# Input norm stages dissolved into the projections around them, in a hybrid mLSTM / HGRN2 layer

**Profile.** How to read it: one execution, slowest core, us unless ns; L and a number is a source line. 1 busy time by engine, 2 the same in 40 slices (tenths; PEclk the granted TensorE clock), 3 DMA queues, 4 the chain that set the end, 5 groups by cost and what they waited for, 6 DMA issues and landing times.

```text
span 1346.6 us, 22314 instructions; the slowest of 8 cores (1335.4 to 1346.6 us)
## 1 busy us (share of the span) xinstructions
PE 971.1 (72%) x5354; PEld 515.9 (38%) x5354; DVE 691.8 (51%) x1610; ACT 541.9 (40%) x1168; POOL 360.0 (27%) x424
## 2 busy tenths in 40 slices
PE   4189888877677773963988787777746877777397
PEld 4144443433233331422445444444423443433143
DVE  0333555554256554145236666677443576777525
ACT  0345555554354331224554655545334332222023
POOL 2011322222204445000103333323330354444400
PEclk9999999998689885985998989888867888888599
DMA  2806211221332121843143324434234254222183
GB/s 72 198 0 96 46 33 32 43 37 21 53 53 48 32 36 33 182 154 119 39 86 79 68 65 95 96 84 94 33 97 69 84 141 99 79 79 83 62 194 141
DMA packets 78807, 106.36 MB, mean 79 GB/s; under 512 B 4731, under 2 KB 63739, under 8 KB 78558
## 3 DMA queue, kind: packets, MB, share of 16 engines
q0 software_dynamic: 16960, 39.85, 18.8%
q1 hardware_dynamic: 61726, 65.08, 15.5%
HBM read 117.78 MB, written 26.98 MB: 107 GB/s over the span
## 4 chain that ended last, share of the span: by engine, by line
PE 45%; DVE 17%; issue 15%; ACT 9%; DMA 7%; POOL 3%; DVEq 2%; POOLq 1%; ACTq 1%; SPq 0%
PE bank L605 19%; PE bank L774 7%; PE bank L651 4%; DMA s_xt<-x 3%; DVE s_AC L1504 2%; DMA s_woB<-w_out 2%; PE bank L700 2%; PE bank L637 2%; DVE s_t1t L1387 1%; PE bank L445 1%; DVE s_SG L1557 1%; POOL s_SQ L1788 1%; DVE s_CF L1334 1%; DVE s_st L1350 1%; DVE s_t1t L1392 1%
## 5 line engine op out<-in xcount | busy, mean ns | idle before, releaser
L605 PE MATMUL bank<-s_xnT,s_wr 128*128 128x384 bf16 (+1 forms) x1920 | 444.0, 386 | 77.1 <-ACT s_QS L960 25.9
L605 PEld LDWEIGHTS bank<-s_xnT,s_wr 128*128 128x128 bf16 x1920 | 192.8, 106 | 265.4 <-issue 153.4
L1037 ACT ACTIVATE s_Stt<-s_SG,s_Rt 128x128 f32<-128x128 f32 x120 | 48.2, 401 | 206.5 <-DVE s_SG L1557 193.7
L1741 POOL DMA_DIRECT2D s_wr<-w_seq x60 | 35.1, 587 | 218.9 <-PE bank L605 118.8
L1788 POOL TENSOR_TENSOR s_SQ<-s_Oh 128x384 bf16<-128x384 f32 (+1 forms) x40 | 38.5, 962 | 193.4 <-ACT s_Oh L1049 180.0
L1557 DVE SCALAR_TENSOR_TENSOR s_SG<-s_SG,s_Rt,bank 128x128 f32<-128x128 f32 x128 | 43.9, 343 | 74.0 <-PE bank L704 39.0
L895 ACT ACTIVATE s_Cd<-s_CF,s_DECb 128x257 bf16<-128x257 f32 x60 | 30.7, 512 | 113.7 <-DVE s_CF L1334 113.7
L1779 POOL TENSOR_TENSOR s_QMf<-s_QS,s_A 128x512 f32<-128x512 bf16 (+2 forms) x40 | 45.2, 1137 | 102.8 <-ACT s_Rt L991 89.3
L700 PE MATMUL bank<-s_Stt,s_QMf 128*128 128x128 f32 x240 | 59.6, 334 | 12.1 <-ACT s_Stt L1037 12.1
L1504 DVE TENSOR_TENSOR_SCAN s_AC<-s_msk,s_A 128x384 f32<-128x384 bf16 (+1 forms) x40 | 42.4, 1059 | 50.5 <-ACT s_A L978 50.4
L1172 ACT ACTIVATE s_junk<-s_Y 128x512 bf16<-128x512 f32 x34 | 21.4, 630 | 116.4 <-DVE s_Y L1691 116.4
(11 more groups left out here) (256 smaller groups left out, 2045.4 us busy)
## 6 DMA issues: line engine op xcount, KB each, us to landing
s_wr<-w_seq POOLq DMA_DIRECT2D x60, 512.0 KB, 6.2
s_xt<-x SPq DMA_DIRECT2D x17, 512.0 KB, 5.4
s_Y<-x SPq DMA_DIRECT2D x17, 512.0 KB, 13.8
y<-s_Y SPq DMA_DIRECT2D x17, 512.0 KB, 2.7
s_Sst<-sS SPq DMA_DIRECT2D x16, 512.0 KB, 5.1
sSo<-s_Sst SPq DMA_DIRECT2D x16, 512.0 KB, 4.2
s_Cst<-sC SPq DMA_DIRECT2D x16, 512.0 KB, 4.1
sCo<-s_Cst SPq DMA_DIRECT2D x16, 512.0 KB, 2.9
```

The source lines that it names most:

```text
L605: m = e.matmul(banks[b][:, 0:n], lhsT=wr[:, slot, k, :], rhs=xnT[:, k, c0:c0 + n], start=k == 0, stop=k == 7)
L1037: e.activation(func=AF.Copy, out=Stt[i % 2][:], in_=SG[:, h, :], scale=Rt[h % 2][:, i:i + 1]).then_inc(*a_tile.up(p, h, i, "St"))
```

**Starting point.**

| what | value |
|---|---|
| profiled execution, its own time | 1348.18 us |
| its span on the slowest core (core 7) | 1346.6 us |
| granted TensorE clock, all cores | 0.861 to 0.872 |
| busy share: TensorE, VectorE, ScalarE, GpSimd | 72%, 51%, 40%, 27% |
| chain that ended last: TensorE, VectorE, issue, ScalarE, DMA | 45%, 17%, 15%, 9%, 7% |
| add of the projection to Y (line 1691), mean | 692 ns |
| scaling of an x tile (line 1230) | 0.75 us |
| power of 128x3 elements on GpSimd (line 1871), mean | 935 ns |
| first instruction of output projection, pass 0 | 533.99 us |
| last matmuls of output projection, pass 0, end | 593.4 us |
| first f projection of pass 1 | 638.65 us |

**Reference program.**

```python
xn = rmsnorm(x, g_norm)                 # x: 2048 (prompt) or 8 (sample) tokens x 1024
xm, zm, om, fh, qh, ih, zh = split(xn @ w_in)        # 7 groups of 1024 columns
# mLSTM group: causal conv, SiLU, q, k, v per head (4 heads)
gates = concat(q, k, v) @ w_gate + b_gate            # q, k, v are linear in xc and xm
hm = mlstm(q, k, v, gates);  hm = (layernorm(hm) * sigmoid(om) + m_skip * xc) * silu(zm)
# HGRN2 group (8 heads): f from fh, q = silu(qh), v = ih
oh = rmsnorm(hgrn2(q, 1 - f, v, log f)) * silu(zh)
y = rmsnorm(x + concat(hm, oh) @ w_out, g_final)
```

**Modification.** The stages fold and norm and their three stage ends are gone (two norms, one fold). In pass 0 the x tiles are loaded first and normed at the head of the HGRN stage: four tiles, f projection of the first half, four tiles, f projection of the second half. The small constants are loaded by ScalarE's queue, and their computation comes behind the squares. The fold products come behind head 0 on TensorE. The tiles of pass 1 are normed in the output projection of pass 0: tiles 0 to 7 each behind one tile's first column half, tile 8 and the transposes of the conv rows behind the first two tiles of the second half. The root moves from ScalarE (ln, exp) to GpSimd (power of -0.5). The order of loads on the two DMA queues changes with it. Two of the PSUM banks, 6 and 7, serve the transposes. The HGRN tiles in SBUF are placed so that the x buffers share memory with tiles that are used later.

Cut to its core:

```diff
+                xtO = [sb("xtO%d" % i, [128, 1024], F32, s4) for i in range(3)]
+                xsbO = [sb("xsbO%d" % i, [128, 1024], BF16, s4) for i in range(2)]
...
+            with ExitStack() as sx:
+                xtH = [sb("xtH%d" % i, [128, 1024], F32, sx) for i in range(3)]
+                xsbH = [sb("xsbH%d" % i, [128, 1024], BF16, sx) for i in range(2)]
+                junkH = sb("junkH", [128, 1024], BF16, sx)
...
-        END = {"fold": 0, "norm0": 1, "hgrn0": 2, "mlstm0": 3, "fin0": 4, "norm1": 5, "hgrn1": 6, "mlstm1": 7, "fin1": 8}
+        END = {"hgrn0": 0, "mlstm0": 1, "fin0": 2, "hgrn1": 3, "mlstm1": 4, "fin1": 5}
...
-            def norm(p):
-                for i in range(tiles(p)):
-                    e.wait_ge(*v_norm.at(p, i, "xsb"))
-                    b = bank(("norm", p, i), v_norm, p, i, "xnT")
-                    for k in range(8):
-                        m = e.transpose(out=bbf(b)[:, k * 128:(k + 1) * 128], in_=xsb[i % 2][:, k * 128:(k + 1) * 128], identity=identb[:])
-                    m.then_inc(*p_norm.up(p, i))
...
+            def norm(p, i):
+                e.wait_ge(*v_norm.at(p, i, "xsb"))
+                b = hbank(ringX, ("norm", p, i), v_norm, p, i, "xnT")
+                for k in range(8):
+                    m = e.transpose(out=bbf(b)[:, k * 128:(k + 1) * 128], in_=xsb[p][i % 2][:, k * 128:(k + 1) * 128], identity=identb[:])
+                m.then_inc(*p_norm.up(p, i))
...
-                for kind in "fq":
-                    for u in range(nu):
-                        fqz(p, 0, kind, u)
+                for u in range(nu):
+                    if p == 0:
+                        for i in range(*units(p)[u][2:4]):
+                            norm(p, i)
+                        e.wait_ge(*v_norm.at(p, i, "xnT"))
+                    fqz(p, 0, "f", u)
+                for u in range(nu):
+                    fqz(p, 0, "q", u)
...
+                    if p == 0 and h == 0:
+                        fold()
...
+                        if p == 0 and hf == 0:
+                            norm(1, i)
+                        elif p == 0 and i == 0:
+                            norm(1, 8)
+                        elif p == 0 and i == 1:
+                            sconv()
...
-            fold()
-            stage_end(e, END["fold"])
             for p in range(2):
-                norm(p)
-                if p == 1:
-                    sconv()
-                stage_end(e, END["norm%d" % p])
                 hgrn(p)
...
-            def norm(p):
-                for i in range(tiles(p)):
-                    sl = i % 3
-                    e.wait_ge(*d_x[sl].at(p, i))
-                    e.activation(out=junk[:], in_=xt[sl][:], func=AF.Square, accum_out=ss1[:, i:i + 1]).then_inc(*a_norm.up(p, i, "ss"))
-                    e.wait_ge(*a_norm.at(p, i, "ss"))
-                    e.activation(out=rs1[:, i:i + 1], in_=ss1[:, i:i + 1], func=AF.Ln, scale=1.0 / 1024.0, bias=epsc[:, 0:1]
-                                 ).then_inc(*a_norm.up(p, i, "ln"))
-                    e.wait_ge(*a_norm.at(p, i, "ln"))
-                    e.activation(out=rs1[:, i:i + 1], in_=rs1[:, i:i + 1], func=AF.Exp, scale=-0.5).then_inc(*a_norm.up(p, i, "rs"))
+                e.wait_ge(*a_const.at("lhomlc"))
+                e.wait_ge(*v_const.at("last"))
+                e.wait_ge(*g_const.at("last"))
+
+            def norm(p, i):
+                e.wait_ge(*d_x[i % 3].at(p, i))
+                if i > 0:
+                    e.wait_ge(*a_norm.at(p, i - 1))
+                e.activation(out=junk[p][:], in_=xt[p][i % 3][:], func=AF.Square, accum_out=ss1[:, i:i + 1]).then_inc(*a_norm.up(p, i))
...
+                if p == 0:
+                    for i in range(8):
+                        norm(0, i)
+                    const()
...
+                        if p == 0 and (hf == 0 or i == 1) and hf + i > 0:
+                            e.wait_ge(*a_norm.at(1, i - 1 if hf == 0 else 8))
+                        if p == 0 and hf == 1 and i == 0:
+                            e.wait_ge(*a_norm.at(1, 7))
                         e.activation(out=junk4[:, 0:512], in_=Y[:, i, hf * 512:(hf + 1) * 512], func=AF.Square, accum_out=ss4[:, hf, i:i + 1]
                                      ).then_inc(*a_fin.up(p, i, hf))
+                        if p == 0 and (hf == 0 or i == 0):
+                            e.wait_ge(*a_fin.at(p, i, hf))
+                            norm(1, i if hf == 0 else 8)
...
+            for a, b in small_loads:
+                e.dma_start(out=a[:], in_=b).then_inc(*d_const.up())
+            e.dma_start(out=bg[:], in_=bg_d).then_inc(*d_const.up())
+            e.dma_start(out=bgf[32:36, :], in_=bg_d).then_inc(*d_const.up())
...
+            def norm_in(p, i):
+                e.wait_ge(*g_norm.at(p, i))
+                if i > 1:
+                    e.wait_ge(*p_norm.at(p, i - 2))
+                e.tensor_scalar(out=xsb[p][i % 2][:], in0=xt[p][i % 3][:], scalar1=rs1[:, i:i + 1], scalar2=None, op0=ALU.mult
+                                ).then_inc(*v_norm.up(p, i, "xsb"))
+
+            def norm_out(p, i):
+                e.wait_ge(*p_norm.at(p, i))
+                e.tensor_tensor(out=xnT[:, :, i * 128:(i + 1) * 128], in0=bbf(ringX.of("norm", p, i)).rearrange("p (k t) -> p k t", k=8),
+                                in1=gcol[:, :].unsqueeze(2).to_broadcast([128, 8, 128]), op=ALU.mult).then_inc(*v_norm.up(p, i, "xnT"))
...
+                if p == 0:
+                    for i in range(9):
+                        if i < 8:
+                            norm_in(0, i)
+                        if i > 0:
+                            norm_out(0, i - 1)
+                    const2()
+                    e.memset(XA[:, :, 0:4], 0.0).then_inc(*v_pad.up(0))
...
+                            if p == 0 and h == 1:
+                                fold()
...
+                        if p == 0 and hf == 0:
+                            norm_in(1, i)
+                            if i > 0:
+                                norm_out(1, i - 1)
+                        elif p == 0 and i == 0:
+                            norm_out(1, 7)
+                            norm_in(1, 8)
+                        elif p == 0 and i == 1:
+                            norm_out(1, 8)
+                        elif p == 0 and i == 2:
+                            e.wait_ge(*p_sct.at())
+                            e.tensor_copy(out=xmS[:, :, 0:3, :], in_=banks[ringX.of("sct")][:, 0:384].rearrange("p (k b j) -> p k j b", k=8, b=16)
+                                          ).then_inc(*v_pad.up("sample"))
...
+            def roots_x(p, i):
+
+                e.wait_ge(*a_norm.at(p, i))
+                e.tensor_scalar(out=rs1[:, i:i + 1], in0=ss1[:, i:i + 1], scalar1=1.0 / 1024.0, scalar2=EPS, op0=ALU.mult, op1=ALU.add
+                                ).then_inc(*g_norm.up(p, i, "ms"))
+                e.wait_ge(*g_norm.at(p, i, "ms"))
+                e.tensor_tensor(out=rs1[:, i:i + 1], in0=rs1[:, i:i + 1], in1=mhalf[:, 0:1], op=ALU.pow).then_inc(*g_norm.up(p, i))
...
+            load_w(0, 0)
             const()
-            stage_end(e, END["fold"])
-            for j in range(5):
-                load_w(0, j)
+            for i in range(8):
+                roots_x(0, i)
+                if i % 2 == 1:
+                    load_w(0, i // 2 + 1)
             for p in range(2):
-                stage_end(e, END["norm%d" % p])
                 hgrn(p)
                 stage_end(e, END["hgrn%d" % p])
...
+                if p == 0:
+                    for i in range(9):
+                        roots_x(1, i)
...
-            for a, b in small_loads:
-                e.dma_start(out=a[:], in_=b).then_inc(*d_const.up())
-            e.dma_start(out=bg[:], in_=bg_d).then_inc(*d_const.up())
-            e.dma_start(out=bgf[32:36, :], in_=bg_d).then_inc(*d_const.up())
+            for i in range(8):
+                if i > 2:
+                    e.wait_ge(*v_norm.at(0, i - 3, "xsb"))
+                e.dma_start(out=xtH[i % 3][:], in_=x_d[i]).then_inc(*d_x[i % 3].up(0, i))
             for a, b in ((wqT, wqT_d), (wkT, wkT_d), (wvT, wvT_d), (wg, wg_d)):
                 e.dma_start(out=a[:], in_=b).then_inc(*d_fold.up())
-            stage_end(e, END["fold"])
             for p in range(2):
-                if p == 1:
-                    e.dma_start(out=sct[:], in_=sconv_d).then_inc(*d_sct.up())
-                for i in range(tiles(p)):
-                    if i > 2:
-                        e.wait_ge(*v_norm.at(p, i - 3, "xsb"))
-                    e.dma_start(out=xt[i % 3][:], in_=x_d[x_row(p, i)]).then_inc(*d_x[i % 3].up(p, i))
-                stage_end(e, END["norm%d" % p])
...
-                for i in range(tiles(p)):
-                    e.dma_start(out=Y[:, i, :], in_=x_d[x_row(p, i)]).then_inc(*d_yx[i].up(p))
+                for i in range(9):
+                    if i < tiles(p):
```

(74 more changed lines are left out.)

**Forecast.** DMA at about 200 GB/s was to pace the start, and TensorE's in-order wait for each tile's norm the output projection. Terms +19 +11 -22 = +8 us gave 1351 us, range 1333 to 1365.

**Effect.** New time over old: 1.0139, so slower.

The changed kernel takes 1363.24 us (median of 4 runs, 1360.47 to 1365.78); the kernel before took 1344.07 us beside it (median of 3, 1342.06 to 1347.23). The ratio of the means is 1.0139, 95% interval 1.0105 to 1.0174: slower by 1.4%. The profiled execution spans 1362.0 us on core 3. Core 3 of the kernel before spans 1343.6 us, so the two can be read side by side, +18.4 us.

The account below looks back on a forecast made before the run.

Parts of the forecast that it names:

- -22 for pass 0: First pass: x loaded first and the fold moved into the HGRN part, predicted to gain about 22 us.
- +19 for the chain: Pass 0's output projection: TensorE waits for each tile's norm, about 6 us more a tile; net loss about 19 us.
- +11 for the clock: Output projection: matmuls mostly at the 1.2 GHz level, 2 us a tile, 16 us in all, most of it expected.
- Its eight matmuls of 3.32 us: Evidence for a lower clock: after idle gaps, eight 512-column matmuls took 3.32 us instead of 1.73.
- The early start: Start of pass 0: x and four weight loads end near 34 us, second f projection near 41 us instead of 76.
- the fold: Fold products, 13.8 us, move into pass 0's HGRN part, where perhaps 3 us fill idle time.
- The opposite outcome: Output projection stays at 2.4 GHz and the fold hides in the first head's gaps: 1336 us; faster by over 0.5%: 0.20.

**Why the prediction was right, and where its terms were off.**

The prediction said slightly slower, 1351 us in a range of 1333 to 1365. The kernel took 1363.24 us against 1344.07, near the range's upper end. The direction and the mechanism held. Of its three terms, -22 for pass 0, +19 for the chain and +11 for the clock, each was off in size.

**The main cause.** In the output projection of pass 0, TensorE waits behind each of nine tiles until an x tile of pass 1 is normed: 5.3 us of idle time or more, then 1.0 us of transposes. From that projection's start to the first f projection of pass 1 the kernel before took 104.4 us on core 3, with a norm stage of about 37.6 us in it; the changed kernel took 138.3 us without one. With the same work and the same loads, and only the transposes taken two tiles later, the stretch took 86.3 us on core 3, and the kernel 0.9774 of the time before (0.9730 to 0.9818). The order of waiting costs 138.3 - 86.3 = 52.0 us. It turns a saving of 18.1 us into a loss of 33.9 us.

**The chain, predicted about 6 us more a tile and a net loss of 19 us at full clock.** The length held. At one tile matmuls end at 548.47 us, and the next tile's begin at 554.77: 6.3 us. The steps named beforehand are all in the chain of waits, as measured there: add to Y 0.7, squares of Y and x 0.7 and 1.2, GpSimd 0.8, scaling 0.76, transposes 1.0. The net loss at full clock was less: 138.3 - 104.4, less the 18.5 us of the clock below, is 15.4 us. The sum at full clock had the transposes at 1.0 us, which is what they take at the lower clock; with full clock restored they took 0.61 us, and nine times 0.4 us would account for the missing 3.6.

**The clock, predicted +11 us ("most of" 16).** This term was too small. With 20 extra matmuls in each wait, the projection's matmuls went back to 3.46 us a tile behind every wait of core 3, and the stretch there fell from 138.3 to 119.8 us (by 16.9 to 21.5 us on all eight cores): the lower clock costs 18.5 us, of which about 3.6 are the transposes'. In the changed kernel the granted clock over the first half is 0.74, a mean of time at 1.2 and at 2.4 GHz, with gaps of 5.3 us or more between the tiles; with the gaps filled it is 0.97. The Trainium skill ("TensorE: Matmul & The Clock Gate", the section on HAM oscillation) describes the same pattern: a loop with a wait in every round lets the clock fall each time, so every round begins cold. The trace agrees: sixteen matmuls took 5.00 us behind such a wait, 3.46 without. The prediction's own evidence was weaker than it said. Its eight matmuls of 3.32 us stood behind idle time of 2.0 us and a few short products, and not behind a gap of this length. Chain and clock together were forecast at +30 us and came to +33.9, as the two misses partly cancel.

**The gain in pass 0, predicted 22 us.** It was 15.9 us on core 3. Two terms were off. The early start was to bring 33 us, with the last x tile in by about 34 us. By the start of the value tokens it had brought 30.8 us on core 3, and 26.7 to 38.2 us over the eight cores. The cores stand in pairs: of 0 and 1, 2 and 3, 4 and 5, 6 and 7, one core each began its value tokens at 44.4 to 45.2 us and the other at 50.8 to 52.4 us. ScalarE's square of the last x tile began at 30.6 us on core 1 and at 38.2 us on core 0, so it is the arrival of x that sets them apart; why x comes earlier on one core of a pair was not tried. The late cores, 0, 3, 5 and 6, had gained 14 to 16 us at the output projection and the other four 22 to 27 us, and the slowest core sets the time.

The other term is the fold. It was to cost 13.8 us less about 3 that idle time would hide, 11 in all. From the value tokens to the gates of pass 0 the heads of core 3 gave back 30.8 - 16.1 = 14.7 us, and those of the other cores 9.1 to 13.7. The fold's own matmuls took 11.1 us, as their first part ran at full clock; nothing of that was hidden, and the clock fell under them, so that the eight dense matmuls behind took 3.41 us instead of 1.73. Those two account for 12.8 of the 14.7 us; what took the rest was not tried.

**The side that did not come.** The opposite outcome was put at 1336 us, for full clock in the projection and the fold hidden. The prediction's own terms do not give that number: full clock alone is +19 - 22, about 1341 us, and the fold hidden as well takes off 11 more, about 1330. With the full clock restored the kernel took 1344.59 us, the time of the kernel before. So even that half gave no gain. With only pass 0's part of the change it took 1329.49 us: what there was to gain without touching the order of the projection.

**What to carry to other kernels.**

Before moving a stage's work between another stage's tiles, list for each engine what it does in order, and ask when the first link of the moved chain can start. If the bottleneck engine asks for the result in the same tile in which the chain starts, its whole length is exposed once per tile. The projection without any norm took 104.4 - 37.6 = 66.8 us here. The norm added 37.6 us to that as a stage of its own, over 70 us with a wait in each tile, and about 20 us when it was asked for two tiles later. A lag of one tile, or x's square put ahead of Y's on ScalarE, was not tried. A gap in a dense loop was priced twice here, once as the gap and once as the slower matmuls behind it (33.5 and 18.5 us). Judge a move by the slowest core: the gain at the head of this kernel, which hangs on loads, differed between cores from 14 to 27 us.

**What the runs showed of the hardware that was not expected.**

- Work without gaps did not keep the clock up. During the fold, 64 float32 matmuls of 8 columns back to back, two matmuls went from 0.22 to 0.43 us, and the granted clock over 106.9 to 118.0 us was 0.62, with TensorE busy for all of the 11.1 us.
- Extra work on the bottleneck engine made the kernel faster: 180 more 512-column matmuls, 20 ahead of each wait, brought 1363.24 down to 1344.59 us (ratio to the kernel before 0.9988 instead of 1.0139).
- The granted clock of the profile's rows can read high at the start of a run. Over 16 to 30 us in the kernel before it reads 1.00, while the fold's pairs of matmuls there take the same 0.43 us as at the lower clock behind head 0. The durations are the surer sign.
- Eight transposes of 128x128 take 1.01 us behind a wait of 5.3 us and 0.61 us where the waits are filled or at most 1.9 us long.
- With x loaded first, the start differs within each pair of cores (0 and 1, 2 and 3, 4 and 5, 6 and 7): the value tokens began at 44.4 to 45.2 us on one core of each pair and at 50.8 to 52.4 us on the other. Before the change the eight cores lay between 78.4 and 82.6 us.
